# Output projection by half tiles in eight decode turns, and an earlier set-up of the decode stage

**Profile.** How to read it: one execution, slowest core, us unless ns; L and a number is a source line. 1 busy time by engine, 2 the same in 40 slices (tenths; PEclk the granted TensorE clock), 3 DMA queues, 4 the chain that set the end, 5 groups by cost and what they waited for, 6 DMA issues and landing times.

```text
span 2281.7 us, 37648 instructions
## 1 busy us (share of the span) xinstructions
PE 2109.0 (92%) x13465; PEld 1747.0 (77%) x13465; DVE 1456.8 (64%) x3055; ACT 891.7 (39%) x1335; POOL 495.1 (22%) x533
## 2 busy tenths in 40 slices
PE   7998996898986899989997899999999999999995
PEld 7997774454453699557686799998999989999894
DVE  4152432233332466899895787777777777777777
ACT  3223843445453322336464233333333333333331
POOL 0002000112123221000002433333333333333330
PEclk9999997999998799999998999999999999999998
DMA  3234934967796996333466998999999999989981
GB/s 123 93 94 158 332 116 163 351 222 251 258 327 197 332 320 210 103 102 152 179 236 255 340 350 304 313 319 318 311 307 308 319 320 308 309 308 321 317 283 67
DMA packets 245316, 570.11 MB, mean 250 GB/s; under 512 B 31539, under 2 KB 110036, under 8 KB 243538
## 3 DMA queue, kind: packets, MB, share of 16 engines
q1 hardware_dynamic: 157042, 295.68, 37.9%
q0 software_dynamic: 88160, 272.90, 34.3%
HBM read 529.73 MB, written 105.12 MB: 278 GB/s over the span
## 4 chain that ended last, share of the span: by engine, by line
PE 80%; DVE 9%; ACT 4%; DMA 2%; issue 2%; SPq 1%; POOL 0%; POOLq 0%; ACTq 0%; DVEq 0%
PE psum L2126 22%; PE psum L2117 17%; PE psum L405 8%; PE psum L1621 5%; PE psum L1900 5%; PE psum L2107 4%; PE psum L1923 3%; PE psum L1122 2%; PE psum L1011 2%; PE psum L1049 1%; PE psum L1022 1%; PE psum L1067 1%; DVE gate_table L1849 1%; PE psum L724 1%; DMA sample<-in_cache_v_sb_dram 1%
## 5 line engine op out<-in xcount | busy, mean ns | idle before, releaser
L2126 PE MATMUL psum<-expert_parts 128*128 128x512 f32 x2304 | 550.3, 394 | 0.8 <-DVE expert_parts L2245 0.8
L2126 PEld LDWEIGHTS psum<-expert_parts 128*128 128x128 f32 x2304 | 426.7, 189 | 87.2 <-DVE expert_parts L2245 1.8
L2117 PE MATMUL psum<-h_parts,expert_parts 128*128 128x384 f32 x2304 | 444.6, 341 | 2.9 <-DVE expert_parts L2240 1.5
L2117 PEld LDWEIGHTS psum<-h_parts,expert_parts 128*128 128x128 f32 x2304 | 403.1, 189 | 10.9 <-issue 1.8
L2187 ACT ACTIVATE expert_parts<-peer 128x1024 fp32r<-128x1024 f32 x128 | 135.8, 1061 | 360.3 <-PE psum L2126 330.5
L2240 DVE TENSOR_TENSOR expert_parts<-psum,expert_parts 128x512 fp32r<-128x512 f32 x192 | 132.8, 691 | 146.6 <-ACT expert_parts L2181 146.6
L2283 DVE SCALAR_TENSOR_TENSOR kept<-experts,kept 128x1024 f32<-128x1024 f32 x160 | 204.9, 1281 | 8.6 <-DMA experts<-in_peer_v_dram,kept 3.0
L2092 POOL DMA_INDIRECT experts<-in_peer_v_dram,kept x160 | 189.7, 1185 | 70.1 <-issue 47.5
L1900 PE MATMUL psum<-h_whole,gate_table 128*128 128x384 f32 x512 | 180.6, 496 | 10.5 <-ACT gate_table L1952 10.5
L405 PE MATMUL psum<-projection_parts 128*128 128x256 f32 (+1 forms) x1440 | 174.6, 283 | 3.8 <-DVE projection_parts L511 3.8
L405 PEld LDWEIGHTS psum<-projection_parts 128*128 128x128 f32 (+1 forms) x1440 | 170.7, 175 | 5.9 <-issue 3.9
(11 more groups left out here) (288 smaller groups left out, 2935.3 us busy)
## 6 DMA issues: line engine op xcount, KB each, us to landing
peer<-in_peer_v_dram SPq DMA_DIRECT2D x128, 512.0 KB, 4.9
peer<-in_peer_u_dram SPq DMA_DIRECT2D x96, 512.0 KB, 5.5
attention<-in_cache_k_sb_dram SPq DMA_DIRECT2D x128, 256.0 KB, 5.4
sample<-in_cache_v_sb_dram POOLq DMA_DIRECT2D x128, 256.0 KB, 4.9
gates_dram<-gate_table SPq DMA_DIRECT2D x12, 2048.0 KB, 7.0
experts<-gates_dram SPq DMA_DIRECT2D x32, 768.0 KB, 6.7
out_dram<-in_state_v_win_dram POOLq DMA_DIRECT2D x20, 1022.0 KB, 22.9
kept<-in_peer_u_dram SPq DMA_DIRECT2D x32, 512.0 KB, 3.4
```

The lines of the kernel that those rows point to most:

```text
L2117: last = pe.matmul(bank(6)[:, 0:ND], lhsT=u_t[s][:, a, k, :], rhs=h1_r[:, b, k, 0:ND], start=(k == 0 and n == 0), stop=(k == KD - 1 and n ...
L2126: last = pe.matmul(bank(2 * t + half), lhsT=weight[s][:, a, t * P:(t + 1) * P], rhs=v_r[s][:, b, half * 512:(half + 1) * 512], start=(firs ...
```

**Starting point.**

- median of 3 runs: 2284.56 us (2283.13 to 2289.30)
- the profiled execution: 2283.45 us, its span 2281.7 us
- TensorE matmul busy: 2109.0 us (92%)
- TensorE weight load busy: 1747.0 us (77%)
- VectorE busy: 1456.8 us (64%)
- ScalarE busy: 891.7 us (39%)
- GpSimd busy: 495.1 us (22%)
- HBM traffic over the span: 278 GB/s

**Task.**

```python
# 8 stick-breaking heads, paged cache of 2048 positions = 16 pages of 128 per sequence
z = concat([q @ k_past.T, q @ k_new.T]) * scale + bias        # masked
log_keep = log_sigmoid(-z)
w = exp(log_sigmoid(z) + (reverse_cumsum(log_keep) - log_keep))
o_sb = w @ concat([v_past, v_new])
# 8 dilated-window heads over a state of 2048 rows, (window, dilation) = (128,1), (512,4), (2048,16)
o_dil = merge_by_denominator(softmax attention per configuration)
# both parts, prompt and samples
h1 = layer_norm(alpha * x + concat([o_sb, o_dil]) @ w_out)
y = layer_norm(alpha * h1 + peer_ffn(h1))                      # 128*128 single-neuron experts
```

**Modification.** The projection of the four prompt tiles is split by output columns into eight halves, one in each of the turns 1 to 8; in turn 8 the half is multiplied in the first four steps, two blocks a step. Residuals follow by halves, and the norms of the tiles move to the turns 3, 5, 7 and 8. The first eight key pages are loaded by SyncE in the prompt attention's program, four when the stick-breaking heads are through and four when the dilated heads are. The first sequence's state keys are transposed into banks 3 and 4 in alternation. The scores of the new keys get a bank of their own (columns of bank 5), and their logarithm, softplus, sums and exponents move into turn 0. The clearing of semaphores moves from behind the prompt's barrier to the end of SyncE's decode program, two reused semaphores become offset counts instead, GpSimd no longer takes part in the prompt's barrier, and SyncE's loop over turns is written out.

```diff
-        ON_FROM = {"kw_in": ("x_in_1", 16)}
+        ON_FROM = {"kw_in": ("x_in_1", 16), "vw_in": ("x_in_2", 16), "dw_rows": ("x_in_3", 16)}
...
-        WITHOUT_POOL = (1, 4)
+        WITHOUT_POOL = (1, 2, 4)
...
-            programs[engine].append(clear_semaphores if engine == "sp" else await_cleared)
...
+        def key_page(sp, g):
+            page = sp.value_load(pages_sb[0:1, g:g + 1], min_val=0, max_val=N_POOL - 1)
+            sp.dma_start(k_page[g % K_SLOTS], cache_k[bass.ds(page, 1)].rearrange("o p c -> (o p) c"))\
+                .then_inc(sem(f"k_page_{g % K_SLOTS}"), 16)
+
+        @part("sp")
+        def _(sp):
+            sp.wait_ge(sem("pages_in"), 16)
+            sp.wait_ge(sem("sb_out"), H)
+            sp.wait_ge(sem("v_sb_out"), 2 * 16)
+            for j in range(K_SLOTS // 2):
+                key_page(sp, j)
+            sp.wait_ge(sem("dl_out"), H)
+            sp.wait_ge(sem("v_dil_out"), (1 + DB) * 16)
+            for j in range(K_SLOTS // 2, K_SLOTS):
+                key_page(sp, j)
...
+        new_bank = bank(5)[:, P:P + DB * HT]
+        def key_bank(b, m):
+            return bank(3 + m % 2 if b == 0 else 3)
...
-            for j in range(K_SLOTS):
-                keys(0, j)
             window_values(0)
-            turn(0, True)
-            with sp.Fori(0, DB - 2) as i:
-                turn(i + 1, True)
-            turn(DB - 1, True)
-            turn(DB, False)
+            for b in range(DB + 1):
+                turn(b, b < DB)
+            clear_semaphores(sp)
...
             def turn_keys(b, m):
                 if m == 0:
                     pe.wait_ge(sem("kw_in"), ON_FROM["kw_in"][1] + 64 * b + 64)
-                    pe.wait_ge(sem("dw_rows"), b + 1)
-                else:
+                    pe.wait_ge(sem("dw_rows"), ON_FROM["dw_rows"][1] + b + 1)
+                elif b == 0 and m >= 2:
+                    pe.wait_ge(sem(f"kw_copied_{m % 2}"), m // 2)
+                elif b >= 1:
                     pe.wait_ge(sem(f"kw_copied_{(m - 1) % 2}"), (4 - (m - 1) % 2) * b + (m - 1) // 2 + 1)
...
             def window_scores(b, ranges):
                 if ranges[0][0] == 0:
-                    if 2 <= b <= 5:
+                    if b >= 2:
                         pe.wait_ge(sem("residual"), b - 1)
...
-            def mix(t, k):
+            def mix(b, k):
+                t, half = (b - 1) // 2, (b - 1) % 2
                 if k == 0:
                     pe.wait_ge(sem("w_out_in"), KD * 16)
-                    pe.wait_ge(sem("dw_turned"), t + 3)
-                for half in range(2):
-                    last = pe.matmul(bank(6 + half), lhsT=o_t[:, k, t * P:(t + 1) * P], rhs=wo_sb[:, k, half * 512:(half + 1) * 512],
-                                     start=(k == 0), stop=(k == KD - 1))
+                    pe.wait_ge(sem("dw_turned"), min(b, DB - 1) + 2)
+                last = pe.matmul(bank(6 + half), lhsT=o_t[:, k, t * P:(t + 1) * P], rhs=wo_sb[:, k, half * 512:(half + 1) * 512],
+                                 start=(k == 0), stop=(k == KD - 1))
...
+                        if b == 0 and s == NEW_SUMS_AT:
+                            new_sums()
...
-                        if 1 <= b <= 4 and MIX_AT <= s < MIX_AT + KD:
-                            mix(b - 1, s - MIX_AT)
+                        if b >= 1 and MIX_AT <= s < MIX_AT + KD:
+                            mix(b, s - MIX_AT)
+                    elif s < KD // 2:
+                        mix(b, 2 * s)
+                        mix(b, 2 * s + 1)
...
-                    if 2 <= b <= 5 and s == DEVIATION_AT:
-                        deviate(b - 2)
+                    if b in (3, 5, 7) and s == DEVIATION_AT:
+                        deviate((b - 3) // 2)
...
             for m in range(1, NW, 2):
                 key_copy(0, m)
-            dve.wait_ge(sem("new_sums"), 1)
...
+            dve.wait_ge(sem("masks_in"), 3 * 16)
...
+            dve.scalar_tensor_tensor(new_z[0:NS], new_bank[0:NS], SCALE, mask_sb[0:NS], ALU.mult, ALU.add)\
+                .then_inc(sem("new_logits"), 1)
...
-            def residual(t):
-                dve.wait_ge(sem("mixed"), t + 1)
-                dve.scalar_tensor_tensor(x_nat[:, t, :], x_nat[:, t, :], ALPHA, bank(6, 2), ALU.mult, ALU.add)\
+            def residual(b):
+                t, half = (b - 1) // 2, (b - 1) % 2
+                dve.wait_ge(sem("mixed"), b)
+                cols = slice(half * 512, (half + 1) * 512)
+                dve.scalar_tensor_tensor(x_nat[:, t, cols], x_nat[:, t, cols], ALPHA, bank(6 + half), ALU.mult, ALU.add)\
                     .then_inc(sem("residual"), 1)
...
+                    if b == DB and s == LAST_RESIDUAL_AT:
+                        residual(b)
+                        dve.wait_ge(sem("residual"), DB)
+                        norm_first(dve, st, x_nat[:, 3, :], row_g1, 4)
+                    if b == DB and s == LAST_NORM_AT:
+                        norm_second(dve, st, x_nat[:, 3, :], row_b1, 4)
```

More of the change, by code:

```diff
@@ L180, in build @@
                  "early_out_0": "x_prompt_in", "early_out_1": "counts_in",
-                 "dw_rows": "dl_neg", "dw_rows_turned": "dl_inverse", "vw_in": "dl_out",
                  "sample_scores": "tail_cleared", "sample_rows_in": "square_in",
@@ L265, in clear_semaphores @@
                 sp.sem_clear(sem(name))
-            sp.drain().then_inc(sem("cleared"), 1)
-        def await_cleared(eng):
-            eng.wait_ge(sem("cleared"), 1)
         programs = {"sp": [], "pe": [], "act": [], "dve": [], "pool": []}
@@ L706, in _ @@
                     softplus(h + 1)
+        k_page = [v_n[kind][:, t, :] for kind in ("sb", "dil") for t in range(K_SLOTS // 2)]
+        cache_k = cache_k_sb.rearrange("g p h d -> g p (h d)")
+        def key_page(sp, g):
[13 more added lines that the diff above has]
+                key_page(sp, j)
         PT_AT = (0, 1, 3, 6)
@@ L875, in build @@
         KEYS_AT, ROWS_AT, STORE_AT = 9, 10, 11
+        NEW_LOG_AT, NEW_SOFTPLUS_AT, NEW_SUMS_AT, NEW_EXP_AT, NEW_WEIGHTS_AT = 1, 3, 4, 6, 7
         WK = NW * P
@@ L880, in build @@
         take_in(work_era, "sample", ALL_COLUMNS - SAMPLE - KD * D - NW * DH)
-        k_page = [v_n[kind][:, t, :] for kind in ("sb", "dil") for t in range(K_SLOTS // 2)]
         v_page = [take(DH) for _ in range(V_SLOTS)]
@@ L910, in build @@
         MIX_AT, NORM_1_AT, DEVIATION_AT, NORM_2_AT = 7, 11, 12, 13
+        LAST_RESIDUAL_AT, LAST_DEVIATION_AT, LAST_NORM_AT = 6, 7, 8
+        new_bank = bank(5)[:, P:P + DB * HT]
         z_pages = ss_z.rearrange("p (j n) -> p j n", j=PAGES + 1)
-        cache_k = cache_k_sb.rearrange("g p h d -> g p (h d)")
         cache_v = cache_v_sb.rearrange("g p h d -> g p (h d)")
@@ L957, in keys @@
                 g = PAGES * b + j
-                page = sp.value_load(pages_sb[0:1, bass.ds(g, 1)], min_val=0, max_val=N_POOL - 1)
                 sp.wait_ge(sem("page_turned"), g + 1)
-                sp.dma_start(k_page[j % K_SLOTS], cache_k[bass.ds(page, 1)].rearrange("o p c -> (o p) c"))\
-                    .then_inc(sem(f"k_page_{j % K_SLOTS}"), 16)
+                key_page(sp, g)
             def turn(b, pages):
@@ L975, in turn @@
                         sp.dma_start(wo_sb[:, s, :], w_out[s * P:(s + 1) * P, :]).then_inc(sem("w_out_in"), 16)
-            sp.wait_ge(sem("pages_in"), 16)
-            for j in range(K_SLOTS):
-                keys(0, j)
             window_values(0)
-            turn(0, True)
-            with sp.Fori(0, DB - 2) as i:
-                turn(i + 1, True)
-            turn(DB - 1, True)
-            turn(DB, False)
+            for b in range(DB + 1):
+                turn(b, b < DB)
+            clear_semaphores(sp)
         @part("pe")
@@ L997, in _ @@
             pe.drain().then_inc(sem("dw_scores"), 1)
[L999 to L1006, removed]
             def turn_page(b, j):
@@ L1062, in turn_keys @@
                     pe.wait_ge(sem("kw_in"), ON_FROM["kw_in"][1] + 64 * b + 64)
-                    pe.wait_ge(sem("dw_rows"), b + 1)
-                else:
+                    pe.wait_ge(sem("dw_rows"), ON_FROM["dw_rows"][1] + b + 1)
+                elif b == 0 and m >= 2:
+                    pe.wait_ge(sem(f"kw_copied_{m % 2}"), m // 2)
+                elif b >= 1:
                     pe.wait_ge(sem(f"kw_copied_{(m - 1) % 2}"), (4 - (m - 1) % 2) * b + (m - 1) // 2 + 1)
                 for pair in range(NPAIR):
-                    last = pe.transpose(bank(3)[:, pair * P:(pair + 1) * P], kw[:, m, pair * P:(pair + 1) * P], ident)
+                    last = pe.transpose(key_bank(b, m)[:, pair * P:(pair + 1) * P], kw[:, m, pair * P:(pair + 1) * P], ident)
                 last.then_inc(sem("kw_turned" if m == NW - 1 else "kw_turn"), 1)
@@ L1095, in weigh_window @@
                     pe.wait_ge(sem("dw_turned"), b + 2)
-                    pe.wait_ge(sem("vw_in"), 64 * b + 64)
+                    pe.wait_ge(sem("vw_in"), ON_FROM["vw_in"][1] + 64 * b + 64)
```

(97 more changed lines are left out.)

**Outcome.** New time over old: 0.9884, so faster.

The changed kernel takes 2259.59 us (median of 4 runs, 2253.78 to 2262.43) against 2285.98 us beside it: the ratio is 0.9884, with a 95% interval of 0.986 to 0.9908, 26 us or 1.2% faster. The profiled execution has a span of 2255.9 us, 25.8 less than before; 23.4 of them are won before the expert queries start, the rest lies in stages that the change doesn't touch, within the spread of the runs.

A forecast was written before the change was run, and what follows sets the result against it. TensorE was taken as mostly the bound; 11 us less at the start, 1 to 2 given back, and net 6 less in the turns were summed to 16 to 18 less: 2267 us, range 2257 to 2275.

The forecast's parts named there:

- what turn 0 gives back: Turn zero: the new keys' logits, moved into it, give back 1 to 2 us of the 11 us won before.
- The start: Start of the decode stage: first key page estimated at 375 rather than 386.31 us, 11 us less.
- seven transpositions at about 1.1 us each, 8 us in all: Start of the decode stage: with two banks the window keys' transpositions follow each other, 8 us in all.
- The early key pages: Start of the decode stage: first key pages already there, counted within the estimate of the first page at 375 us.
- The turns: Decode turns: one to four lose 26.6 us, five to seven gain 19.9; with the eighth, net 6 us less.
- The strongest rival: Decode turns: transfers set the pace, one to four stay at 49.99 us, kernel 2300 us; only "slower" has a chance, 0.02.
- fits in TensorE's wait: Eighth turn: its half tile fits in TensorE's 8.1 us wait for VectorE's suffix sums, at most 2 us over.
- GpSimd: Barrier: GpSimd's absence from it was priced at nothing.

**Why the prediction was right, and where its terms were off.**

The kernel became faster by 26 us, from 2285.98 to 2259.59, where 16 to 18 were forecast (2267, range 2257 to 2275): inside the range, near its lower end. The forecast's own terms, 11 less 1 to 2 at the start and 6 in the turns, make 15 to 16; 16 to 18 comes out only if what turn 0 gives back is left out. Two causes make up the gain. The main one is the earlier start of the decode stage: with the projection put back to whole tiles and the start kept, the kernel took 2272.38 us, 14 us below the kernel before. The other is the projection by halves: alone it took 2275.72 us, 9 us below. In the two traces 14.2 of the 25.8 us are won by the end of turn 0, 6.6 in turns 1 to 7, 2.3 in the last turn and 2.6 behind the stage, where the kernels do the same work.

- The start was forecast at 11 us less up to the first key page; it was 15.3. The mechanism was right: the state keys no longer wait for masks and softplus, and two banks let the transpositions follow each other. The step that was mis-sized is "seven transpositions at about 1.1 us each, 8 us in all": they took 5.5 us. That price was read from a stretch at a granted clock of 0.50 (1.2 GHz), in which TensorE idled between transpositions. Closed up, they raised the clock to 1.00 (2.4 GHz) on the way, and the first page found it there. With one bank put back the granted clock stayed at 0.50 for 13 us and the first page came 6.9 us later, 4.5 of them waits for copies and 2.4 the clock; with the new keys put first again it came 6.3 us later. The two account for the 13.0 us by which the first page moved closer to VectorE's first memset. The rest of the 15.3 is the 2.3 us by which the stage began earlier in these two traces. With the clearing of the semaphores off the barrier, the memset followed ScalarE's last copy after 0.1 us instead of 2.8; the forecast gave this no price of its own.
- The Trainium skill, page "TensorE: Matmul & The Clock Gate", Part 1, says that the throttled state is the default and that activity releases it. The traces agree: the granted clock is 0.50 in the old transpositions with their gaps, and 1.00 in the stretch behind the new ones without.
- That turn 0 gives back 1 to 2 us for the new keys' logits held: 32.0 us from its first page to the first sequence's logarithm instead of 31.0.
- The early key pages were counted as part of the earlier first page. They are hardly part of it: loaded behind the barrier, they delayed it by 0.9 us only. Their worth lies later, in a turn 0 in which transfers are at their full share (1.04, 400 GB/s): the stage took 4.9 us longer, and the kernel 2266.97 us.
- The turns came out as forecast: turns 1 to 4 lost 28.9 us (26.6 forecast), turns 5 to 7 gained 22.3 (19.9), net 6.6. The strongest rival, transfers that hold the long turns at 49.99 us, was wrong: turns 2 to 4 fell to between 41.8 and 43.1.
- The last turn was forecast at 0 to 2 us more for its half tile and became 2.3 us shorter. The step "fits in TensorE's wait" was right for the room and wrong about what the wait did to the clock. Idle for 8.1 us, TensorE had fallen to a granted clock of 0.50 to 0.61, and the suffix sums took 2.05 and 1.91 us in the kernel before; with the half tile in the wait they took 1.10 and 1.02 at 1.00. With seven of its eight blocks left out, the last turn went back to 26.0 us although it had 6 us less to do.
- GpSimd was priced at nothing in the barrier. It was not tried alone, so its part stays open; before, VectorE's first memset waited for SyncE's clearing, and both went in one step.

The parts of the start do not add up one by one: put back singly, the order of the new keys, the one bank and the late pages cost 7.2, 7.4 and 4.9 us of the stage from VectorE's first memset on, all of them together 11.7. That late pages cost nothing when TensorE starts late anyway would explain part of it; this was not tried.

**What to carry to other kernels.**

A duration read from a stretch in which TensorE idles between small jobs can be a price at the lower clock, here 1.11 us for what later took 0.66: ask what the same rows take once the gaps close, and look at the granted clock of that stretch first. Work that has to be done anyway is best put into a wait that stands before TensorE's critical products, as it may cost less than nothing: here the last turn became 2.3 us shorter with it. A load moved ahead of a barrier is worth what it takes out of a stretch of full transfers, even where TensorE's waits for those loads hardly change, here 3.7 against 3.4 us.

**Not expected of the hardware.**

The half tile in the last turn does not always hold the clock: with one bank for the first keys, where nothing near the last turn was changed, the same products stood in the wait, yet the granted clock came to 0.85 there, the second sum took 1.92 us and the turn 25.5 us, against 23.8 to 24.1 in the four other traces that have the whole half tile there. Why is open. And transfers reached a share of 1.04 with 405 GB/s in turn 0 of the changed kernel, while its decode stage as a whole has a share of 0.81 and 274 GB/s.
